# A hybrid decoder layer: the first norm's root applied where the input projection leaves PSUM

## The diff under test

The raw rows are turned once, and each turned piece is taken as it stands: ScalarE writes the hi part (times the norm's gain), VectorE the lo part and the raw copy. The second turning and the scaling of the rows are gone. The reciprocal root of each row is applied in the evictions of the jobs: as a scalar of the partition where the rows are on the partitions (kv, mv), and as a multiplication by `rstd_b`, a 128 x 576 tile, elsewhere (q, gates, mu, mo). `rstd_b` is made by GpSimd (five diagonals), TensorE (five matmuls of ones by them, inside the first job) and ScalarE. VectorE now evicts both halves of the q, mu and mo jobs, and ScalarE's sigmoid of mo runs in SBUF behind it. The sample rows are loaded twice, into partitions 0 to 63 and 64 to 127. Slabs 0 and 1 are issued right behind x, and the small vectors behind them, with the gate weights. The first job takes its pieces as they come. Of the diff, all but these parts is left out:

```diff
+        rstd_b, diag = RC[:, 16408:16408 + T], RA[:, 0:640].rearrange("p (i n) -> p i n", i=NTILE)
...
+        MV_JOB = jobs.index((7, "mv", 0))
+        RAW_BANK = [2, 5, 6, 7]
+        TURNED = [1, 2, 3, 5, 6, 7, 8, 9]
+        XHI = [1, 2, 3, 5, 6, 7, 8, 9]
+        XLO = [1, 2, 4, 6, 7, 8, 9, 10]
...
+            pool.wait_ge(S("x_turned"), KD + 1)
+            pool.wait_ge(S("x_scaled"), 1)
+            for i in range(NTILE):
+                rows = TROWS[i]
+                last = g.tensor_tensor(diag[0:rows, i, 0:rows], ident[0:rows, 0:rows],
+                                       ss[0:rows, 1, i:i + 1].to_broadcast([rows, rows]), ALU.mult)
+            last.then_inc(S("pool_step"), 1)
...
+            a.activation(small[0:1, 6:7], small[0:1, 3:4], ACT.Sqrt)
+            act.wait_ge(S("vec_in"), 16)
+            row_squares(0)
+            act.wait_ge(S("wg_in"), 16)
+            row_squares(1)
...
+            act.wait_ge(S("setup_dve"), 1)
+            turned_hi(0)
+            act.wait_ge(S("x_in"), 3 * 16)
+            row_squares(2)
+            turned_hi(1)
+            row_squares(3)
+            turned_hi(2)
+            act.wait_ge(S("xn_dve"), 3)
+            a.activation(xin_hi[:, :, SEQ:T], xsmp, ACT.Copy).then_inc(S("xn_act"), 1)
+            turned_hi(3)
             split_hi(0)
-            act.wait_ge(S("setup_dve"), 2)
-            for k in range(KD):
-                act.wait_ge(S("x_turned"), KD + k + 1)
-                a.activation(xin_hi[:, k, 0:SEQ], ps[1 + k % 4][:, :], ACT.Copy,
-                             scale=vcol[:, V_GMIX + k:V_GMIX + k + 1]).then_inc(S("xn_act"), 1)
-            act.wait_ge(S("xn_dve"), KD + 1)
-            a.activation(xin_hi[:, :, SEQ:T], xsmp, ACT.Copy).then_inc(S("xn_act"), 1)
-            act.wait_ge(S("wg_in"), 48)
+            turned_hi(4)
+            act.wait_ge(S("smp_in"), 2 * 16)
+            row_squares(4).then_inc(S("act_stat"), 1)
+            act.wait_ge(S("act_stat"), 1)
+            a.activation(ss[:, 1, :], ss[:, 0, :], ACT.Sqrt, bias=small[:, 0:1], scale=1.0 / D).then_inc(S("act_stat"), 1)
+            for k in range(5, KD):
+                turned_hi(k)
+            split_hi(1)
...
+            act.wait_ge(S("x_turned"), KD + 2)
+            a.activation(rstd_b[:, 0:SEQ], ps[4][:, :], ACT.Copy)
+            a.activation(rstd_b[:, SEQ:T], ps[1][:, 0:NSMP], ACT.Copy).then_inc(S("xn_act"), 1)
...
+                if kind == "mo":
+                    act.wait_ge(S("ev_dve"), evac[n][1])
+                    a.activation(moT[:, i, :], moT[:, i, :], ACT.Sigmoid).then_inc(S("ev_act"), 1)
...
+            t.transpose(ps[0][:, 0:KD], vrows[V_GMIX:V_GMIX + KD, :], ident[0:KD, 0:KD]).then_inc(S("cols_made"), 1)
+            pe.wait_ge(S("vec_in"), 16)
+            pe.wait_ge(S("wg_in"), 16)
             for k in range(KD):
                 if k >= 4:
-                    pe.wait_ge(S("x_dve"), k - 3)
-                turn_tokens(xtok, k, ps[5]).then_inc(S("x_turned"), 1)
-            pe.wait_ge(S("vec_in"), 14 * 16)
-            t.transpose(ps[0][:, 0:V_ROWS], vrows[0:V_ROWS, :], ident[0:V_ROWS, 0:V_ROWS])
-            for k in range(MH):
-                t.transpose(ps[0][:, V_MCS + 24 * k:V_MCS + 24 * k + 24], mcs[0:24, k * P:(k + 1) * P], ident[0:24, 0:24])
-            t.transpose(ps[0][:, V_N:V_N + 32], nrows[0:32, :], ident[0:32, 0:32]).then_inc(S("cols_made"), 1)
-            pe.wait_ge(S("x_dve"), KD + 1)
-            pe.wait_ge(S("x_scaled"), 1)
-            for k in range(KD):
-                if k >= 4:
-                    pe.wait_ge(S("xn_dve"), k - 3)
-                turn_tokens(xs, k, ps[6]).then_inc(S("x_turned"), 1)
-
...
+            def row_scales():
+
+                pe.wait_ge(S("pool_step"), 5)
+                pe.wait_ge(S("x_dve"), 3)
+                for i in range(4):
+                    t.matmul(ps[4][:, i * P:(i + 1) * P], ones[:], diag[:, i, :], start=True, stop=True)
+                t.matmul(ps[1][:, 0:NSMP], ones[0:NSMP, :], diag[0:NSMP, 4, 0:NSMP], start=True,
+                         stop=True).then_inc(S("x_turned"), 1)
...
-            pe.wait_ge(S("xn_act"), KD + 1)
-            pe.wait_ge(S("xn_dve"), KD + 2)
...
+                if n == 0:
+                    pe.wait_ge(S("xn_dve"), 5)
+                if n == 1:
+                    pe.wait_ge(S("xn_act"), KD + 2)
+                if n == 2:
+                    pe.wait_ge(S("x_dve"), 6)
...
+                    if n == 0:
+                        pe.wait_ge(S("xn_dve"), XLO[k])
+                    if n == 0 and k == KD - 1:
+                        row_scales()
...
-            link(v.reciprocal(ss[:, 1, :], ss[:, 1, :]))
-            for i in range(NTILE):
-                rows = TROWS[i]
-                last = v.tensor_scalar(xs[0:rows, i, :], xtok[0:rows, i, :], ss[0:rows, 1, i:i + 1], None, ALU.mult)
-            last.then_inc(S("x_scaled"), 1)
...
+            turned_raw(0)
+            turned_lo(0)
+            turned_raw(1)
+            turned_lo(1)
+            dve.wait_ge(S("x_turned"), 4)
+            v.tensor_tensor(xsmp, ps[1][:, :].rearrange("p (k t) -> p k t", k=KD),
+                            vcol[:, V_GMIX:V_GMIX + KD].unsqueeze(2).to_broadcast([P, KD, NSMP]), ALU.mult).then_inc(S("xn_dve"), 1)
+            v.tensor_copy(x_raw[:, :, SEQ:T], ps[1][:, :].rearrange("p (k t) -> p k t", k=KD)).then_inc(S("x_dve"), 1)
+            turned_raw(2)
+            turned_lo(2)
+            dve.wait_ge(S("xn_act"), 4)
+            dve.wait_ge(S("xn_dve"), 3)
+            v.tensor_tensor(xin_lo[:, :, SEQ:T], xsmp, xin_hi[:, :, SEQ:T].bitcast(F32), ALU.subtract).then_inc(S("xn_dve"), 1)
+            turned_raw(3)
+            turned_lo(3)
             split_lo(0)
...
+            turned_lo(4)
+            dve.wait_ge(S("act_stat"), 2)
+            v.reciprocal(ss[:, 1, :], ss[:, 1, :]).then_inc(S("x_scaled"), 1)
+            for k in range(5, KD):
+                turned_lo(k)
+            turned_raw(4)
...
+                    v.tensor_tensor(qT[:, i, 0:TA], bank[:, 0:TA], rstd_b[:, 0:TA], ALU.mult)
+                    v.tensor_tensor(qT[:, i, TA:T], smp[:, 0:TB], rstd_b[:, TA:T], ALU.mult)
...
+                elif kind == "mo":
+                    v.tensor_tensor(moT[:, i, 0:TA], bank[:, 0:TA], rstd_b[:, 0:TA], ALU.mult)
+                    v.tensor_tensor(moT[:, i, TA:T], smp[:, 0:TB], rstd_b[:, TA:T], ALU.mult).then_inc(S("ev_dve"), 1)
...
+                if n == 0:
+                    for k in range(5, KD):
+                        turned_raw(k)
+                    dve.wait_ge(S("w_hi"), 3)
+                    v.tensor_tensor(wg_lo, b3["wg"], wg_hi.bitcast(F32), ALU.subtract).then_inc(S("w_lo"), 1)
+                if n == 1:
+                    other_setup()
...
+                if i == 0:
+                    sp.dma_start(vrows[V_GMIX:V_GMIX + 8, :], A["g_mix"][0].rearrange("(k p) -> k p", p=P)).then_inc(S("x_in"), 16)
+            for r in range(2):
+                sp.dma_start(xtok[NSMP * r:NSMP * (r + 1), 4, :], A["x_sample"].rearrange("b t f -> (b t) f"))\
+                    .then_inc(S("smp_in"), 16)
...
+            slab(0)
+            slab(1)
+            sp.wait_ge(S("vec_in"), 16)
+            sp.wait_ge(S("wg_in"), 16)
+            sp.wait_ge(S("pool_step"), 1)
+            sp.dma_start(wg[:, :, 0:MH], w_in[:, :, 2840:2844]).then_inc(S("wg_in"), 16)
```

More of the change, by code:

```diff
@@ L355, in _ @@
             g.memset(small[:, 3:5], 1.0)
+            g.memset(ident[:], 0.0)
             g.memset(ones[:], 1.0).then_inc(S("filled"), 1)
+            g.memset(b3["wg"], 0.0)
             pool.wait_ge(S("filled"), 1)
@@ L518, in _, with row_squares, turned_hi @@
             a = nc.scalar
-            act.wait_ge(S("filled"), 1)
-            act.wait_ge(S("x_in"), 5 * 16)
-            for i in range(NTILE):
[L523 to L526, removed]
+            def row_squares(i):
+                return a.activation(xs[:, i, :], xtok[:, i, :], ACT.Square, accum_out=ss[:, 0, i:i + 1])
+            def turned_hi(k):
+                act.wait_ge(S("x_turned"), TURNED[k])
+                a.activation(xin_hi[:, k, 0:SEQ], ps[RAW_BANK[k % 4]][:, :], ACT.Copy,
+                             scale=vcol[:, V_GMIX + k:V_GMIX + k + 1]).then_inc(S("xn_act"), 1)
+            act.wait_ge(S("filled"), 1)
+            a.activation(small[0:1, 6:7], small[0:1, 3:4], ACT.Sqrt)
[3 more added lines that the diff above has]
+            row_squares(1)
             def split_hi(n):
@@ L546, in _ @@
+            act.wait_ge(S("wg_in"), 4 * 16)
             a.activation(wg_hi, b3["wg"], ACT.Copy).then_inc(S("w_hi"), 1)
-            split_hi(1)
             act.wait_ge(S("pool_step"), 3)
-            act.wait_ge(S("rows_moved"), 16)
             for n, (_, kind, i) in enumerate(jobs):
-                bank, rest = ps[n % 3][:, 0:TA], ps[3 + n % 2][:, 0:TB]
                 rows = TROWS[i]
-                if kind in ("q", "mu", "mo") or (kind in ("kv", "mv") and i % 2):
```

(170 more changed lines are left out.)

43 lines of the change are left out of this document (10 added, 33 removed).

## The computation

```python
def rmsnorm(x, g):
    xf = x.astype(jnp.float32)
    y = xf * lax.rsqrt(jnp.mean(xf * xf, axis=-1, keepdims=True) + EPS)
    return (y * g.astype(jnp.float32)).astype(x.dtype)
...
    xn = rmsnorm(x, g_mix)
    q, kvc, kvs, kvw, gt, mu, mv, mo, mi, mf = jnp.split(
        xn @ w_in, np.cumsum(IN_SPLITS)[:-1].tolist(), axis=-1)
...
    out = (hn + skip * uc) * jax.nn.sigmoid(o)
...
def compress_blocks(rows, pe, w1, w2):
...
    return jax.nn.silu(blk @ w1) @ w2
```

## Baseline

| | |
|---|---|
| median of 3 runs | 1162.04 us (1160.21 to 1163.78) |
| the profiled execution | 1163.79 us, span 1162.1 us |
| TensorE (PE) busy | 1068.2 us, 92% of the span |
| VectorE (DVE) busy | 606.5 us, 52% |
| ScalarE (ACT) busy | 409.2 us, 35% |
| chain that ended last | PE 82%, DVE 8%, ACT 4%, DMA 3%, issue 2% |
| PE busy in 45 to 50 us | 4.30 us of 5 |
| PE busy in 50 to 60, 60 to 80, 80 to 100 us | 10.00, 20.00, 20.00 us: all of it |
| PE busy in 100 to 150, 150 to 200 us | 47.89 and 50.00 us of 50 |
| PE busy in 200 to 250 us | 44.59 us of 50 |

### Its profile

The page is one execution under the profiler, slowest core; times in us unless marked ns, Lnnn a source line. Parts: engine busy times, 40 slices in busy tenths (PEclk is TensorE's granted clock), DMA queues, the critical chain, the costliest instruction groups (busy, mean ns, idle before and its releaser), DMA issues.

```text
span 1162.1 us, 19519 instructions
## 1 busy us (share of the span) xinstructions
PE 1068.2 (92%) x7897; PEld 952.3 (82%) x7897; DVE 606.5 (52%) x1287; ACT 409.2 (35%) x772; POOL 137.8 (12%) x187
## 2 busy tenths in 40 slices
PE   4799999899999987998877999999999999989996
PEld 2699999888876664665544899999999999989996
DVE  2523725344416665566576643767676666932222
ACT  3313412233304334443656433332333234522122
POOL 4000020000111230002474000000000000000000
PEclk9999999899959997998899999999999999999999
DMA  7522051633151124435200222222332221223312
GB/s 192 199 74 73 1 206 55 236 144 144 18 222 40 39 84 195 184 112 146 86 1 19 125 74 75 76 75 79 103 100 91 75 75 51 70 71 79 99 50 82
DMA packets 87594, 113.99 MB, mean 98 GB/s; under 512 B 18102, under 2 KB 78616, under 8 KB 85167
## 3 DMA queue, kind: packets, MB, share of 16 engines
q1 hardware_dynamic: 81391, 70.34, 20.0%
q0 software_dynamic: 6144, 42.83, 9.9%
HBM read 103.06 MB, written 13.59 MB: 100 GB/s over the span
## 4 chain that ended last, share of the span: by engine, by line
PE 82%; DVE 8%; ACT 4%; DMA 3%; issue 2%; SPq 0%; POOL 0%; DVEq 0%; ACTq 0%; PEldq 0%
PE banks L1482 13%; PE banks L1480 11%; PE banks L1019 7%; PE banks L966 5%; PE banks L1518 5%; PE banks L1517 4%; PE banks L969 4%; PE banks L970 4%; PE banks L1003 3%; PE banks L1435 2%; PE banks L1434 2%; PE banks L1549 2%; PE banks L1183 1%; PE banks L1194 1%; PE banks L918 1%
## 5 line engine op out<-in xcount | busy, mean ns | idle before, releaser
L1482 PE MATMUL banks<-xnT_r,RB_r 128*128 128x320 f32 x352 | 109.7, 312 | 0.0
L1482 PE MATMUL banks<-xnT_r,ring_r 128*128 128x320 f32 x352 | 109.4, 311 | 0.0
L1480 PE MATMUL banks<-xnT_r,RB_r 128*128 128x256 f32 x352 | 103.2, 293 | 0.0
L1480 PE MATMUL banks<-xnT_r,ring_r 128*128 128x256 f32 x352 | 98.8, 281 | 0.0
L1019 PE MATMUL banks<-RA,RB 128*128 128x128 f32 (+1 forms) x576 | 86.1, 296 | 5.6 <-DVE RA L1753 4.0
L1019 PEld LDWEIGHTS banks<-RA,RB 128*128 128x128 f32 x576 | 78.4, 208 | 9.9 <-DVE RA L1753 5.9
L1482 PE MATMUL banks<-RC_r,RB_r 128*128 128x320 f32 x264 | 82.3, 312 | 0.0
L1480 PE MATMUL banks<-RC_r,RB_r 128*128 128x256 f32 x264 | 74.2, 281 | 0.0
L2127 DVE TENSOR_TENSOR ring_r<-ring,RB_r 128x2048 fp32r<-128x2048 f32 x22 | 49.4, 2288 | 38.1 <-ACT RB_r L804 38.1
L1480 PEld LDWEIGHTS banks<-xnT_r,RB_r 128*128 128x128 f32 x352 | 67.0, 190 | 1.2
L1480 PEld LDWEIGHTS banks<-xnT_r,ring_r 128*128 128x128 f32 x352 | 67.6, 192 | 0.0
(11 more groups left out here) (636 smaller groups left out, 2961.5 us busy)
## 6 DMA issues: line engine op xcount, KB each, us to landing
ring<-in_w_up_dram SPq DMA_DIRECT2D x22, 1024.0 KB
ring<-in_w_down_dram SPq DMA_DIRECT2D x8, 1408.0 KB, 7.0
ring<-in_w_in_dram SPq DMA_DIRECT2D x9, 1024.0 KB, 5.3
RB<-in_state_win_dram SPq DMA_DIRECT2D x8, 512.0 KB, 6.4
out_win_s_dram<-in_state_win_dram POOLq DMA_DIRECT2D x1, 4032.0 KB
xsp<-RC SPq DMA_DIRECT2D x1, 2304.0 KB, 11.6
xT<-xsp SPq DMA_DIRECT2D x1, 2304.0 KB, 14.6
RA<-in_x_prompt_dram SPq DMA_DIRECT2D x4, 512.0 KB, 5.9
```

Of the source, the lines that this page charges most:

```text
L1480: t.matmul(ps[4 + par][:, w * UA:(w + 1) * UA], wk[:, w, k, c], x[:, 0:UA], skip_group_check=True, **first)
L1482: last = t.matmul(ps[2 * par + w][:, 0:UB], wk[:, w, k, c], x[:, UA:T], **on)
```

## Forecast, written ahead of the run

The prediction took getting x ready, not arithmetic, to bound the kernel at its start. From 1162 us it took off 18 us won there and added 11 us lost at hsum, giving 1155 us, range 1147 to 1162.

## Measured

Run time stayed within half a per cent, down by 0.4%.

The changed kernel takes 1154.99 us (median of 8 runs, 1154.32 to 1159.92), the kernel before 1161.12 us (8 runs, 1157.32 to 1163.91). The ratio is 0.996, 95% interval 0.9943 to 0.9978: faster by 6.1 us. The profiled execution of the changed kernel took 1158.64 us, its span is 1156.9 us.

What follows compares the result with a forecast made beforehand.

Steps and rivals of the forecast that it cites:

- That the start carries through: Projection: TensorE is busy nearly all the time from its first matmul, so the start's gain lasts unless a later wait intervenes.
- The size of the gain at the start: Start of the projection: first job starts near 25 us instead of 45.70, a gain of about 18 us.
- the landing of x: Start of the kernel: the first piece of x was estimated ready near 12 us.
- The steps from the first piece to the first job: Start: four pieces 5.8 us, sample-row passes 2.1, wait for the samples' turning 2, slab 0's lo part 2.3.
- The stretching of the first job: First projection job: piecewise feeding and five small matmuls for the row scales stretch it by 1 to 2 us.
- That the other evictions hide behind the jobs: Projection: VectorE's evictions other than the last mo job's hide behind jobs of about 6.4 us.
- The loss at hsum: End of the projection: 10.2 us of hsum and 0.9 us of eviction move onto the path, about 11 us lost.
- The way to the other side: Start: early slabs and doubled sample rows queue with x, first job near 34 us, time about 1165 us; slower: 0.06.

## Looking back

### Why the prediction was right in its time and wrong in two of its terms

The forecast was 1155 us (1147 to 1162), from 18 us won at the start and 11 us lost at the end of the projection. Measured were 1154.99 us, against 1161.12 us before.

**The main cause.** The change turns x once instead of twice and doesn't scale the rows first, so the projection's first matmul starts at 29.6 us instead of 45.7, and at the end of the projection the kernel is 12.8 us ahead. But it also makes VectorE evict the mo jobs, the last ones of the projection, and hsum, a sum of 32 small instructions that the block compression needs, stands behind them in VectorE's order. TensorE then waits 11.4 us for hsum, and 2.3 us of lead are left. With hsum alone moved ahead of the last evictions the changed kernel took 1145.04 us, 9.9 us less; with hsum alone held back the kernel before took 1169.51 us, 8.6 us more. That the early start comes from the missing second turning and scaling is read from the chains of both traces; no run put them back. So the change is worth 6.1 us with hsum behind the last eviction, and 15.9 us with hsum ahead of it.

**That the start carries through (right).** The step said that TensorE is busy nearly all the time from the first matmul on, so that what the start gains is kept. From the fourth q job to the first kv job the lead stayed at 13.8 us, and 12.8 were left at the end of the projection. The 15.9 us that the kernel gained with hsum moved are not this lead alone: 2.7 us of them arose in the compression.

**The size of the gain at the start (missed).** I put the first turned piece ready near 12 us and the first job's start near 25. The piece was turned from 18.18 us and the job started at 29.62. What failed is the landing of x, which was mis-sized at 12 us: all transpositions of a piece need all four tiles, and the last was in at 17.81 us, later than anything that the chain before waited for (15.28 us, the sample rows). I had taken the landing of the prompt's tiles as earlier, without a row for it. With the first two weight slabs, which the change issues right behind x, held until x was in, x came at 15.0 us (one execution) and the kernel took 1152.45 us. That speaks for the slabs as part of it; what holds x until 15 us stays open. The steps from the first piece to the first job were a little too long: 13 us expected, 11.4 measured. The sum itself was rounded down: a start at 25 us instead of 45.7, less 1 to 2 us, is 19 to 20 us and not 18. So 4.6 us too early a start became 3.5 us too large a gain, 18 against the 14.5 us of lead at the first job's eviction.

**The stretching of the first job (right).** 1 to 2 us expected, for a job fed piece by piece that also makes the row scales; the lead went from 16.1 to 14.5 us.

**What the sum left out inside the projection.** The lead fell by 0.7 us where the transpositions of the small vectors now stand, between the third and fourth job, and by 1.0 us in the kv and mv jobs, where TensorE's waits for VectorE grew from 2.1 to 3.1 us. That the other evictions hide behind the jobs is right but for this.

**The loss at hsum (right).** 10.2 us of hsum and 0.9 us of eviction, 11 us, were expected; the lead fell by 10.5 us there. In the time of the whole kernel, moving hsum ahead gave 9.9 us and holding it back cost the kernel before 8.6 us.

**What came back (missed).** The sum had no term for the compression. There the lead grew by 2.8 us, and the traces put it down to TensorE's clock: 1.7 us right behind hsum, where the kernel before had 6.0 us of its weight products at a granted clock of 0.50 and the changed one 2.5 us, and 1.2 us in the last 20 us of the layer, where the clock fell 1.7 us later against the work. The second gather of cache rows, for which VectorE waited 3.1 us before and not at all after, suggests itself as the cause, but it cost TensorE nothing that shows. No run changed the clock alone; this is read from six traces.

**How the sum came out.** In the traces it is -12.8 + 10.5 - 2.8 = -5.1 us, in my sum -18 + 11 = -7. The gain at the start of 18 us met 14.5, and 1.7 us more went inside the projection. That term was thus 5 us too large, and the 2.8 us left out made up for half of it. The median difference of 6.1 us lies between the two. That 1155 us agrees with the median within 0.1 us is chance: my base was 1162.04 us, the median over more runs is 1161.12, and the executions spread over 5.6 us (changed) and 6.6 us (before).

**The way to the other side.** I feared that the early slabs and the doubled sample rows would hold the first job until 34 us. The mechanism has something to it, the size doesn't: the start came at 29.6 us, the second copy of the sample rows, added alone to the kernel before, went with a first turning 1.35 us later (one execution), and holding the slabs brought the start forward by 2.8 us, of which 1.1 lie beyond the scatter between executions. The sum for that case, 1165 us, charged 13 us for hsum where the forecast charged 11, without a reason.

**Why hsum is so long.** Its 30 instructions of 128 elements a partition are busy 349 ns each and stand back to back: they take 9.71 us with 0.5 us of idle time among them. The Trainium skill (VectorE: DVE Perf Modes, The TRN2 errata — SBUF-src ops pay a fixed extra latency per instruction) gives (N + 151) / 0.96 ns for a float32 `tensor_tensor` of N elements. For 512 elements that is 691 ns, and the trace agrees (a mean of 692 ns over 20 of them from SBUF). For 128 it is an estimate of 291 ns for another kind of instruction, here 349, and 157 ns of the 291 don't depend on N. The trace alone says the same of hsum's own kind: with 600 elements it took 844 ns, so by an estimate from these two rows some 215 of the 349 ns are fixed, and hsum is long for its little work.

### What to carry to other kernels

When an eviction moves from one engine to another, read what stands behind it in the new engine's order: work that ran in that engine's idle time is now released only by the end of the stage, and if the next stage waits for it, its whole duration is exposed (11.4 us here), however idle the engine looks. Place such work into the gaps between the last evictions; it was worth 9.9 us here. A load that wasn't the last to land before may be after: a start that leans on it needs a row for its own landing. And before a small difference is put down to a wait, compare the granted clock over the same work: the wait for the gather (3.1 us) looked like the 2.8 us that came back, and the clock accounts for them.

### What the runs showed of the hardware

**TensorE's clock at the seam.** The view by stretches (us, then busy time of PE, PEld, DVE, ACT and POOL, then granted clock, DMA share, GB/s), of the changed kernel:

```profile
202.00:205.00 3.00, 0.80 (x4) 0.83 (x4) 2.56 (x7) 0.00 (x0) 0.00 (x0) 0.50 0.01 5
205.00:208.00 3.00, 2.49 (x10) 2.01 (x11) 2.34 (x3) 0.51 (x3) 0.94 (x1) 0.50 0.00 0
208.00:211.00 3.00, 3.00 (x19) 3.00 (x19) 0.45 (x1) 1.60 (x2) 0.00 (x0) 0.64 0.85 257
211.00:214.00 3.00, 3.00 (x30) 3.00 (x29) 2.16 (x3) 0.60 (x1) 0.00 (x0) 1.00 0.97 415
```

and of the kernel before:

```profile
205.00:208.00 3.00, 1.20 (x9) 0.91 (x7) 1.41 (x2) 0.95 (x4) 0.96 (x1) 1.00 0.35 103
208.00:211.00 3.00, 2.33 (x13) 2.05 (x14) 1.72 (x2) 1.72 (x2) 0.93 (x1) 0.66 0.95 322
211.00:214.00 3.00, 3.00 (x16) 3.00 (x15) 0.69 (x1) 0.16 (x1) 0.00 (x0) 0.50 0.95 345
```

A granted clock of 0.50 is the lower level, 1.2 GHz, and 1.00 the upper, 2.4 GHz. The wait of 11.4 us would seem to cost the slower clock on top. But the kernel before fell to 0.50 at the same seam, behind a far shorter lull (1.20 us busy of 3), and it fell later, under its matmuls; the changed kernel fell while TensorE waited and was back at 1.00 2.5 us after its first weight product, the kernel before 6.0 us after its own. So at this seam the clock favoured the kernel with the long wait, by 1.7 us.

**The span of one profiled execution.** The profiled execution of the changed kernel took 1158.64 us and its median is 1154.99, that of the kernel before 1163.79 and 1161.12. x was in at 16.1 and 17.8 us in two kernels whose starts are the same, and the stretch from the end of the compression's first layer to the up projection, which no edit of the experiments touched, took 362.8 to 364.6 us in the six traces. A term of 2 us is at the edge of what a pair of traces can carry here.
